# A hybrid diffusion step on one core: mixed rows kept on chip, three block buffers, longer expert rows, three kept blocks

### What does this kernel compute?

```python
h2 = rmsnorm(x, norm_ffn) * (1 + sc2) + sh2
# top-1 of 4 groups, top-2 of its 8 experts; combine[token, expert] holds the two weights
for each expert e:                               # w_e_gate, w_e_up: [1024, 256]; w_e_down: [256, 1024]
    hid = silu(h2 @ w_e_gate[e]) * (h2 @ w_e_up[e]) * combine[:, e]
    y   = y + hid @ w_e_down[e]
x = x + g2 * y
out = rmsnorm(x, norm_final)
```

### What was edited?

- `x1` stays in `qkv_region`; its store (L1262) and its reload (L835) are gone, and with them SP's wait for the store (L810). Set 4 moves to the upper half of `hyena_region`, set 5 to the lower half, its down matrix to `padded_region` and, for the second half, to two half-width pieces, loaded by two transfers of 2 KB rows instead of one of 4 KB rows.
- `BUFS` is 3 instead of 4, for the gathered rows and for the results. There is one `mod_of` buffer instead of two, so the modulation of block n waits for result n-1.
- Gate and up are loaded as `(p k)`: eight rows, one run of 8 KB per partition. So that the products still match, `h2row` is written with its channels in another order, by two DVE instructions of 512 elements instead of one of 1024, and the POOL addition reads its second operand in runs of four elements.
- `KEPT` is 3: block 29 is no longer scattered, PE adds three blocks to each tile, and `LAST_SENT` is block 28. DVE makes the one-hot matrices in blocks 29, 30 and 31.
- `norm_final` is loaded by SP after the pair rows, at the end of its queue; DVE's final loop still waits for it before its first addition.
- SP loads down before gate and up for position 5, and the gate modulation rows are copied by DVE before the counting instead of after it.

The core of the diff:

```diff
-KEPT = 2
+KEPT = 3
@@ normal_rows
-                stt(h2row[:, t % 2, :], x1[:, t, :], rstd[:, t:t + 1], rowb[:, 4 + min(t, 1), :], ALU.mult, ALU.mult
-                    ).then_inc(h2a_done, 1)
+                for h in range(2):
+                    part = [x.rearrange("p (q h k) -> p q h k", h=2, k=4)[:, :, h, :] for x in (x1[:, t, :], rowb[:, 4 + min(t, 1), :])]
+                    stt(h2row[:, t % 2, HD2 * h:HD2 * (h + 1)].rearrange("p (q k) -> p q k", k=4), part[0],
+                        rstd[:, t:t + 1], part[1], ALU.mult, ALU.mult).then_inc(h2a_done, 1)
@@ pool
-                pool.tensor_tensor(h2row[:, t % 2, :], h2row[:, t % 2, :], rowb[:, 6 + k, :], ALU.add
+                rows = h2row[:, t % 2, :].rearrange("p (h q k) -> p h q k", h=2, k=4)
+                pool.tensor_tensor(rows, rows, rowb[:, 6 + k, :].rearrange("p (q h k) -> p h q k", h=2, k=4), ALU.add
@@ act, step hb
-                    if k0:
-                        act.dma_start(x1_d[P * t:P * (t + 1), :], x1[:, t, :]).then_inc(x1_out, 16)
@@ sets and buffers
-                 (RQ[:, 4 * T:4 * T + 4096], RQ[:, 4 * T + 4096:12 * T], RD[:, 4096:5120]),
-                 (RH[:, 4096:8192], RH[:, 1024:2048], RY[:, 2816:3840])]
+                 (RH[:, 4096:8192], RD[:, 4096:5120], RY[:, 2816:3840]),
+                 (RH[:, 0:4096], RP[:, 5312 - D:5312], None)]
...
+        APART = SETS - 1
+        apart_halves = [RQ[:, 2048:2560], RH[:, 8192:8192 + HD2]]
+        DOWN = [48 if s == APART else 32 for s in range(SETS)]
...
-        BUFS = 4
+        BUFS = 3
@@ sp
-            wg = I["w_e_gate"].rearrange("l g e (h p k) f -> (l g e) p h (k f)", h=2, p=P)
-            wu = I["w_e_up"].rearrange("l g e (h p k) f -> (l g e) p h (k f)", h=2, p=P)
+            wg = I["w_e_gate"].rearrange("l g e (p k) f -> (l g e) p (k f)", p=P)
+            wu = I["w_e_up"].rearrange("l g e (p k) f -> (l g e) p (k f)", p=P)
...
-            sp.wait_ge(x1_out, 16 * NT)
             load_expert(expert_at(EARLY), EARLY)
             e = expert_at(EARLY + 1)
+            load_down(e, EARLY + 1, wd_full[EARLY + 1])
+            sp.wait_ge(gates_kept, 1)
             load_up(e, EARLY + 1, w_full[EARLY + 1])
-            sp.wait_ge(gates_kept, 1)
-            load_down(e, EARLY + 1, wd_full[EARLY + 1])
...
             for t in range(NT):
                 load_pairs(t)
-                sp.dma_start(x1[:, t, :], x1_d[P * t:P * (t + 1), :]).then_inc(fin_in[t], 16)
+            sp.wait_ge(gu_full, END[max(pos for pos in range(EXPERTS) if pos % SETS == 4)] + 1)
+            sp.dma_start(fin_n, I["norm_final"].partition_broadcast(P)).then_inc(nfin_in, 16)
@@ dve, result
+                if not isinstance(n, int) or n:
+                    dve.wait_ge(dn_free, n)
+                stt(mod_of, mod_more, wprompt[:, col:col + 1], mod_latent, ALU.mult, ALU.add).then_inc(mod_made, 1)
@@ dve, block loop
-                elif n in (NBLK - 8, NBLK - 7):
-                    one_hots(n - NBLK + 8)
+                elif n >= NBLK - KEPT:
+                    if n == NBLK - KEPT:
+                        dve.wait_ge(gu_full, END[max(pos for pos in range(EXPERTS) if pos % SETS == 3)] + 1)
+                    one_hots(n - NBLK + KEPT)
```

More of the change, by code:

```diff
@@ L779, in load_down @@
             def load_down(e, s, done):
+                src = wd[bass.ds(e, 1)].rearrange("a p k n -> (a p) k n")
                 for f in range(2):
-                    src = wd[e][:, f, :] if isinstance(e, int) else wd[bass.ds(e, 1)].rearrange("a p k n -> (a p) k n")[:, f, :]
-                    sp.dma_start(wsets[s][2][f], src).then_inc(done, 16)
+                    if s == APART and f == 1:
+                        for half in range(2):
+                            sp.dma_start(second(s, f, half), src[:, f, HD2 * half:HD2 * (half + 1)]).then_inc(done, 16)
+                    else:
+                        sp.dma_start(wsets[s][2][f], src[:, f, :]).then_inc(done, 16)
             def load_expert(e, s):
@@ L860, in _ @@
             own.put(pool.memset(vrows[0], 0.0))
-            own.put(pool.memset(pwb[:], 0.0))
+            own.put(pool.memset(pwb, 0.0))
             pool.wait_ge(pool_own, 2)
@@ L1947, in weights_of_rows @@
                 link(ts(wprompt[:, 0:ROWCOLS], WP_PS[:, 0:ROWCOLS], 0.0, None, ALU.is_lt))
+            for h in range(2):
+                at, half = slice(CAP * h, CAP * (h + 1)), slice(HD2 * h, HD2 * (h + 1))
+                prompt, latent = (rowb[at, i, half].rearrange("p (i d) -> p i d", i=2) for i in range(2))
+                put(dve.tensor_copy(mod_latent[at], latent))
+                put(tt(mod_more[at], prompt, latent, ALU.subtract))
+            own.wait()
+            dve.sem_inc(gates_kept, 1)
             put(ts(early_narrow, rank, EARLY - 0.5, None, ALU.is_lt))
@@ L1956, in _ @@
             dve.tensor_reduce(cnt[0:32, 0:1], fl5[0:32, 0:BLOCKS], AX.X, ALU.add).then_inc(flags_done, 1)
[L1958 to L1962, removed]
-            own.wait()
-            dve.sem_inc(gates_kept, 1)
             def count_further():
@@ L2007, in result @@
                     dve.wait_ge(y_sent[b], sent)
[L2008 removed]
+                stt(yg[b], MD[u], wsize[:, col:col + 1], mod_of.rearrange("p i d -> p (i d)"), ALU.mult, ALU.mult
+                    ).then_inc(dn_free, 1)
             def result_of(n):
@@ L2501, in down @@
                         ins = mm(MD[u][CAP * half:CAP * (half + 1), :], hidT[u][:, CAP * f:CAP * (f + 1)],
-                                 wsets[s][2][f][:, HD2 * half:HD2 * (half + 1)], start=(f == 0), stop=(f == 1))
+                                 second(s, f, half), start=(f == 0), stop=(f == 1))
                 ins.then_inc(dn_full, 1)
@@ L2527, in down_two @@
                                      hidT[u][:, CAP * f + HALFCAP * i:CAP * f + HALFCAP * (i + 1)],
-                                     wsets[s][2][f][:, HD2 * half:HD2 * (half + 1)], start=(f == 0), stop=(f == 1),
+                                     second(s, f, half), start=(f == 0), stop=(f == 1),
                                      tile_position=(0, at))
```

65 lines of the change are left out of this document (33 added, 32 removed).

### What did one profiled run look like?

The page is one execution under the profiler, slowest core; times in us unless marked ns, Lnnn a source line. Parts: engine busy times, 40 slices in busy tenths (PEclk is TensorE's granted clock), DMA queues, the critical chain, the costliest instruction groups (busy, mean ns, idle before and its releaser), DMA issues. The chain is left out here.

```text
span 1067.3 us, 13966 instructions
## 1 busy us (share of the span) xinstructions
PE 999.7 (94%) x5099; PEld 603.9 (57%) x5099; DVE 568.4 (53%) x1313; ACT 228.8 (21%) x453; POOL 207.8 (19%) x271
## 2 busy tenths in 40 slices
PE   4999999999999999999999999999989999985867
PEld 2567776876655555666665666555555555543422
DVE  4577758043788678777769342246544222322217
ACT  4120001000345454444421000121211111100103
POOL 2350000010692001111111511121121333331100
PEclk9999999999999999999999999999999999987989
DMA  9851210340543342232222831661999999999996
GB/s 322 285 165 55 79 46 34 96 141 6 174 137 121 119 156 82 79 119 79 80 79 80 309 94 40 230 185 64 381 401 374 408 408 408 406 406 406 404 370 269
DMA packets 102820, 216.07 MB, mean 202 GB/s; under 512 B 8630, under 2 KB 64372, under 8 KB 102624
## 3 DMA queue, kind: packets, MB, share of 16 engines
q1 hardware_dynamic: 90000, 187.06, 48.7%
q0 software_dynamic: 11936, 25.45, 7.0%
q10 hardware_dynamic: 816, 2.66, 0.6%
HBM read 203.71 MB, written 23.02 MB: 212 GB/s over the span
## 5 line engine op out<-in xcount | busy, mean ns | idle before, releaser
L2101 PE MATMUL pair<-hT_region,ring_region 128*128 128x512 f32 x192 | 98.3, 594 | 0.0
L995 POOL TENSOR_TENSOR dft_region<-dft_region,padded_region 128x640 f32<-128x640 f32 x24 | 38.5, 1603 | 300.0 <-DVE padded_region L1615 300.0
L2108 PE MATMUL pair<-hT_region,ring_region 128*128 128x320 f32 x336 | 94.8, 435 | 0.1
L2108 PEld LDWEIGHTS pair<-hT_region,ring_region 128*128 128x128 f32 x336 | 62.9, 190 | 29.2 <-issue 3.9
L1994 DVE TENSOR_TENSOR mixer_region<-pair,mixer_region 128x128 f32<-128x128 f32 x32 | 9.3, 291 | 131.2 <-ACT mixer_region L1279 83.1
L2153 PE MATMUL pair<-ring_region,dft_region 128*128 128x512 f32 x160 | 73.1, 607 | 2.4 <-issue 2.3
L1015 POOL DMA_INDIRECT moe_pairs<-padded_region,bias_region x30 | 30.8, 1025 | 162.6 <-DVE padded_region L2008 155.2
L2100 PEld LDWEIGHTS pair<-hT_region,ring_region 128*128 128x128 f32 x192 | 35.4, 190 | 46.4 <-issue 42.7
L1693 DVE SCALAR_TENSOR_TENSOR ring_region<-ring_region,scT 128x256 f32<-128x256 f32 x112 | 56.4, 503 | 0.0
L1693 DVE SCALAR_TENSOR_TENSOR hyena_region<-ring_region,scT,hyena_region 128x256 f32<-128x256 f32 x112 | 56.0, 500 | 0.0
L1279 ACT ACTIVATE mixer_region<-pair 128x128 f32<-128x128 f32 x32 | 8.9, 278 | 203.9 <-PE pair L2484 130.8
(11 more groups left out here) (511 smaller groups left out, 1921.7 us busy)
## 6 DMA issues: line engine op xcount, KB each, us to landing
ring_region<-in_w_ada SPq DMA_DIRECT2D x24, 1024.0 KB, 7.9
ring_region<-in_w_gate SPq DMA_DIRECT2D x16, 1024.0 KB, 5.6
ring_region<-in_w_in SPq DMA_DIRECT2D x13, 1024.0 KB, 5.4
ring_region<-in_w_e_gate SPq DMA_DIRECT2D x11, 1024.0 KB
ring_region<-in_w_e_up SPq DMA_DIRECT2D x11, 1024.0 KB
ring_region<-in_w_e_down SPq DMA_DIRECT2D x20, 512.0 KB
qkv_region<-in_w_e_down SPq DMA_DIRECT2D x17, 512.0 KB
hT_region<-in_w_e_gate SPq DMA_DIRECT2D x6, 1024.0 KB
```

The costliest lines, as they stand in the source:

```text
L995: pool.tensor_tensor(merged[:, dj, :], merged[:, dj, :], gtmp, ALU.add).then_inc(merged_add, 1)
L2101: return mm(ps_[0:m, W0 + TC:1024], lhsT, rhs[:, TC:T], start=start, stop=stop)
L2108: ins = mm(out, weights[:, kt, :], columns[:, kt, :], start=(kt == 0), stop=(kt == KD // 2 - 1))
```

### How fast was the old version?

| | us |
|---|---|
| three runs | 1068.01, 1069.61, 1070.46 (median 1069.61) |
| the profiled execution | 1068.91 |
| its span | 1067.3 |

### Did it help?

New time over old: 1.0053, so slower.

The changed kernel takes 1075.2 us (median of 5 runs, 1072.16 to 1076.12), the kernel before 1069.13 us; the ratio is 1.0053, 95% interval 1.0041 to 1.0064. The change makes it slower by some 6 us. The profiled execution took 1076.12 us, with a span of 1074.5 us; before, the span was 1067.3 us.

What follows compares the result with a forecast made beforehand. DMA engines bound the expert part from 808 us. It ends 3.8 us earlier, but PE's third tile starts at 1049.5, three tiles take 14.4, the end 7.4, the clock 1.0: span 1072.3, time 1074.6 us, range 1071.5 to 1078.5.

Steps and rivals of the forecast that it cites:

- 1.0 us for the clock: Tail: PE's pause before its third tile may drop its clock, 0 to 2.9 us, taken as 1.0.
- The late norm_final: Tail: norm_final, queued last, lands at 1050.8 us less the expert part's gain; PE's third tile waits 3.3 us.
- The third kept block: Tail: two more PE products per tile, 0.96 us, five times, 4.8 us; PE alone sets the pace, 4.79 per tile.
- Down of block 29 ahead of block 31: PE before block 31's up products: 1.9 us of products fit before the weights land at 1031.68 us, cost 0.
- The longer runs: Expert loads behind the seam: 9.2 ns saved per packet, 3.7 us gained, ends 0 and 5.5.
- the halves: Down of set 5 loaded in two halves: 8 packets more per engine, four times, 0.3 us lost.
- The seam: Where position 7's load is issued, 808.17 us, and the DMA bound begins; POOL's addition ahead costs 0.3 us.
- Three buffers: Expert part: gathers take 7.2 us, PE is ahead by some 29 us, so cost 0 and no PE wait.
- Rival D: Expert part: gathers come late with three buffers, 7 to 8 us more, 1082 us; chance 0.11.
- Mixed rows: Stores before the seam worth nothing; tail reload falls to 2.6 us per tile, but PE keeps its pace: 0.
- Rival B: Tail: norm_final lands early enough that PE runs through without waiting, 1070.3 us; chance 0.17.
- rival C: Expert part: the DMA stage gains about 11 us instead of 3.8, 1066 to 1067.3 us; chance 0.22.

Runs made afterwards that it cites:

- kept_two: The changed kernel with two kept blocks instead of three, norm_final still last: 1076.2 us, ratio 1.0065.
- norm_first: The changed kernel with norm_final loaded behind the last expert weights and ahead of the pair rows: 1071.08 us, ratio 1.0025.
- twelve fillers: Twelve instead of nine unused PE products ahead of block 0: changed kernel with two kept blocks, norm_final first, 1067.15 us; kernel before with longer runs, 1068.58 us.
- before_three_buffers: The kernel before with three gather and result buffers instead of four, nothing else: 1069.31 us, ratio 1.0008.
- kept_two_norm_first: The changed kernel with two kept blocks and norm_final loaded ahead of the pair rows: 1068.18 us, ratio 0.9996.

### Why was the prediction right, and where not?

I said 1074.6 us and slower; it is 1075.2. Its mechanism is what the runs show, but one cover failed, one wait was denied that is there, and one term shows in the ratios only in part. That the number came so close is in part luck: from load 7 to the end I had 264.1 us (1072.3 - 808.17) against 263.9 and 263.2 measured, but norm_final landed 0.9 and 0.2 us later than I had it, counted from load 7, and the 1.0 us for the clock was not spent: two misses that nearly cancel.

**The late norm_final.** I had it at 1050.8 less what the expert part gains, 1047.0; it landed at 1050.33 and 1047.69, of which 2.5 and 0.5 us are the later load 7. PE's pause was 2.48 and 2.66 us where I had 3.3, as PE itself was later, with block 31 (below) starting 1.3 to 2.1 us later than forecast. The 1.0 us for the clock was not spent here: PE's products behind the pause took 1.96 and 2.85 us, the full pace. In kept_two, behind 5.25 us, the products took 2.3 us more, of which DVE waited out 1.02. norm_first gives the price of the late load: 1.9 to 2.6 us in the profiles, less than the pause I forecast, and 3 to 4.6 us in the ratios.

**The third kept block.** 0.96 us a tile as read from the earlier trace rows, measured 0.86 (4.69 against 3.83): 4.3 us in the tail where nothing hides it, 4.9 in all, of which 0.5 us is the later start of the first tile. The sum counted it only behind PE's pause, in three of five tiles; the products of the first two lie under the wait for norm_final.

**Down of block 29 ahead of block 31: the step that failed.** I gave it 0, because 1.9 us would fit between 1029 us and the landing at 1031.68. The gap was narrower than I read it: the bracket of block 31 in the earlier trace rows has PE standing still for 1.90 us, since 1029.78 us, which leaves nothing over. And the longer runs make it narrower still. PE ahead of block 31, first in kept_two, then in the changed kernel:

```profile
1028.63 1.12 PE L2122 MATMUL pair<-constants,mixer_region 128*128 128x128 f32 x5
1031.24 3.67 PE L2502 MATMUL pair<-hT_region,padded_region 128*64 128x256 f32 x32 [1.49 <-DMA hT_region<-in_w_e_up]
```

```profile
1029.65 0.75 PE L2122 MATMUL pair<-constants,mixer_region 128*128 128x128 f32 x4
1030.33 1.08 PE L2519 MATMUL pair<-dft_region,mixer_region 128*64 128x512 f32 x4
```

With two kept blocks the gap is 1.49 us here and 1.4 to 1.6 in the other kernels with longer runs. With three, the down products and the transpose behind them take 2.13 us (1032.46 - 1030.33). So PE, not DMA, starts block 31: 221.8, 221.8 and 221.0 us behind load 7 in the kernels with three kept blocks and longer runs, against 220.8 and 220.9 with two. Block 31 starts 1.7 to 2.5 us earlier than before, not 3.8; 1.1 us of that shortfall is there with two kept blocks too (2.6 to 2.7 us earlier), so it belongs to the DMA terms of the sum, and up to 1.0 us to this step. It cost nothing in the end, as norm_final was later still; with norm_final first it shows, 0.9 us at block 31 (221.8 against 220.9) and 0.5 us at the first tile (230.3 against 229.9).

**The longer runs.** Predicted 3.7 us for 400 packets an engine, with 0.3 lost by the halves; measured 3.3 us without the halves and 2.6 to 3.3 with them, 8.3 ns a packet. The cited rule of the Trainium skill (DMA: Bandwidth & Descriptors, section Bandwidth), a fixed cost of about 3 cycles a packet, gave an estimate of 1.4 us; the profiles of these runs don't agree with it (3.3 us), while the intervals of the two ratios (0.6 and 1.3 us) hold it and leave out my 3.7. The 0.7 us for the scatter saved has no run of its own. The halves, for which I had 0.3 us, take between 0 and 0.6: block 31 starts 220.8 and 220.9 us behind load 7 in the changed kernel with two kept blocks against 220.2 in the kernel before with longer runs, but 220.7 against 220.8 in the same two with twelve fillers. How much of the 3.3 us an average execution keeps, and so whether my sum is right for the reason I gave or some 2 us of luck is in it, stays open: the changed kernel is 5.7 to 7.3 us slower by its two ratios, a little more than the 5.0 I forecast, as it would be if part of this term were missing.

**The seam.** The 0.3 us for POOL's addition in runs of four were 0: it takes 2.35 us as in the earlier trace rows (changed kernel):

```profile
L1016 POOL TENSOR_TENSOR mixer_region<-mixer_region,hyena_region 128x1024 f32<-128x1024 f32 x5 | 11.7, 2345 | 74.7 <-DVE mixer_region L1473 74.7
```

**Three buffers.** I said that no PE wait on the gathers would be seen. There are eight between 812 and 1020 us, 5.8 us in sum. That they cost nothing is argued, not shown by a run of the changed kernel with four buffers: PE later stands still for 5.36 us until block 30's weights land, so it had that much in hand. Rival D is out by its price, not by the absence of its wait. Three buffers alone don't bring these waits (one of 0.6 us in before_three_buffers); what does is open. **Mixed rows:** 0, as said.

The 10.8 us of the earlier trace rows that I read as a wait for weights stand there under "issue", which names no releaser; the earlier trace rows, which carries the argument, does name the weights. Rival B failed by norm_final's landing, rival C by the landing of block 31's weights: no more was gained than the packets say.

### What carries over to other kernels?

Before a load is put last in a full queue, look for the first instruction that needs it: here 0.5 MB behind the pair rows stopped an engine for 8 us, and the same load ahead of them cost nothing that the tail shows. Two added costs that end in the same wait don't add, and neither can be judged by removing it alone. Measure a cover by the idle time that the trace gives in the bracket, not by the distance of two rounded times, and check it again when another term of the same sum moves one of its ends.

None of the variants is clearly better than the kernel before by more than 0.2%: the lowest ratios are those of the longer runs alone (0.9994 and 0.9988) and of the changed kernel with two kept blocks and norm_final first, with twelve fillers or nine (0.9993 and 0.9996), and their intervals overlap.

### What did the runs show of the hardware?

Packets of 8 KB instead of two of 4 KB raised what a full queue moves from 406 or 407 to 413 or 414 GB/s. Equal programs spread over 5 us of 1068, and the traces show some of the places: a short wait behind which PE works at the lower clock. Waits of nearly the same length differ in that. Block 28's up products behind 2.27 us in kept_two, and behind 2.29 us in kept_two_norm_first:

```profile
1006.75 5.16 PE L2502 MATMUL pair<-hyena_region,padded_region 128*64 128x256 f32 x32 [2.27 <-DMA hyena_region<-in_w_e_up]
```

```profile
1007.36 3.67 PE L2502 MATMUL pair<-hyena_region,padded_region 128*64 128x256 f32 x32 [2.29 <-DMA hyena_region<-in_w_e_up]
```

So a fixed price for such a pause can't be set from one execution. Behind pauses of 1.5 to 3.3 us the up products of one expert took 0 to 1.7 us more than 3.67 us in the rows shown here, and 2.8 more in the earlier trace rows.
